# Expert rows gated as they leave PSUM and split into three bf16 parts, and the one-hot products in bf16

## The chip, the cores and the metric

One core of a Trainium2 chip runs the whole program. The time is device microseconds for one execution; lower is better. Five engines work side by side and meet through semaphores: TensorE (PE, with its weight loads PEld), VectorE (DVE), ScalarE (ACT), GpSimd (POOL) and SyncE (SP), which issues nearly all weight loads.

## The reference, cut to what matters

Two layers of a streaming encoder run on 288 rows (256 of a prompt, 32 of a sample) of width 1024. Each layer has a mixer and then a mixture of experts, which is what the change touches:

```
gates = sum over the 8 picked experts of one_hot(expert, 64) * weight       # (288, 64)
for each of 64 experts:
    hid = silu(x @ g_w) * (x @ u_w)              # 1024 -> 256
    acc = acc + gate[:, None] * (hid @ d_w)      # 256 -> 1024
x = x + gt2 * (acc + shared expert)
```

All inputs, weights and outputs are float32.

## The kernel before, in words

The kernel does not run every expert on all 288 rows. Experts are sorted by how many rows picked them, and a layer's 64 experts are packed into 30 rounds of 128 row places (`ROUNDS`, lines 54 to 70): one expert with 128 places, two with 64, two with 96 and 32, or four with 32. For a round, POOL fetches the picked rows from DRAM (L1821, `gather`), TensorE transposes them (`take`, L642; ACT and DVE copy the result out of banks 4 and 5), multiplies by the gate and up weights in two halves (`up`, L656), ACT and DVE form silu(gate) * up, TensorE transposes that (`hidden`, L670) and multiplies by the down weights (`down`, L678). The 128 x 1024 product lies in PSUM banks 0 and 1. ACT copies its left half to SBUF (L1151) and DVE its right half (L1590), into `yb`, which has two buffers.

`add` (L697) brings the rows back to their places: for each of 8 chunks of 128 columns, TensorE multiplies the chunk of `yb`, as weights, by a one-hot matrix of 128 row places x 288 rows (`onehot`, float32), in which each one is replaced by the row's gate (L1540). The result, 128 x 288 in PSUM, is multiplied by the modulation and added to `x` by DVE, in two instructions for the two row groups (L1592, recorded at line 1273). A chunk's bank (`ADD_BANKS`) is used by two chunks of a round, and banks 4 and 5 by `take` as well.

The order on each engine is written out by hand. On TensorE, loop r holds: tables of round r+3, `hidden(r-1)`, `take(r+1)`, `up(r, 0)`, `add(r-2)` chunks 0 to 3, `up(r, 1)`, `down(r-1)`, `add(r-2)` chunks 4 to 7. `take(r+1)` waits, from r = 3 on, until DVE has added chunks 4 and 5 of round r-3 (L646 and 647). On DVE, loop r holds: copy of the transposed hidden rows, row numbers and gates of round r+3, its half of `take(r+1)`, selection of round r+4, one-hot of round r-1, additions of chunks 0 to 3 of round r-2, silu * up, `rows(r-1)` (the copy at L1590), additions of chunks 4 to 7. After the last round both engines finish rounds 28 and 29 in the same manner, and nothing of another layer can be put between.

Weights come in units of 1 MB (128 x 2048 float32) through 13 slots, in a fixed order: the gate/up units of a round, then the down units of the round before. A load (L353) waits until the unit that held its slot has been used.

Of the kernel before, what the change touches and what calls it, by code (L numbers as in the profile page):

```python
# [13 lines left out]
BF16 = mybir.dt.bfloat16  # L14
ALU = mybir.AluOpType
# [128 lines left out]
def slots_of(units):  # L144
# [13 lines left out]
 proj_ps proj_ev v_ps v_ev v_ev0 pad conv hst gate_ps gate_e lru_a lru_w ya  # L158
 s_ps s_sm p_exp p_nrm pt_ps pt_sb pv_ps pv_sb out_ps out_x
 tm_ps tm_sb h2_st lg_ps zeroed score sct_ps mask picked cnt_ps pick_ps pick_sb perm perm_ps order mask_s  # L160
 rank_ps flag gate_parts sel tab_ps ig tab_e onehot
 shu_ps shu_sb shh shd_ps shd_x
 xg0 xg1 trx xta xtb up sg hd trh ht dn ya_e yb_e add_ps add_x
 ab_ps ab_act ab_sb ab_e gcum_ps gcum_e gdec
 padc cc cacc csilu lsq lss lrms qk_n gb_ps gb_e ldif lexp nmat kk_ps tk_ps tk_sb um
 y_ps y_sb z_ps xd u_ps batch ws_ps vn o_ps su_ps s_new o_sb osq oss on
# [6 lines left out]
def build(nc, t):  # L173
# [95 lines left out]

    place = [0]  # L270
    cv = carver(place)
    rows3 = cv(3, D)
    xgb, yb = cv(2, D), rows3[:, 0:2, :]
    xgT = cv(2, KC, 128)
    sel = cv(4, 3, 64).bitcast(BF16)
    silu_b, hid = cv(1, DE)[:, 0, :], cv(1, DE)[:, 0, :]
# [9 lines left out]
    keyr, tier, perm, capr, ranks = (cv(1, NE)[:, 0, :] for _ in range(5))  # L286
    keyc, tiec, rank = (cv(1, 1)[:, 0, :] for _ in range(3))
    quads, half, third = cv(1, 4)[:, 0, :], cv(1, 2)[:, 0, :], cv(1, 2)[:, 0, :]
    ids_at, onehot = cv(1, T)[:, 0, :], cv(2, T)
    rowf, rowg = cv(1, NR)[:, 0, :], cv(1, NR)[:, 0, :]  # L290
    rowi = cv(1, NR)[:, 0, :].bitcast(I32)
    gtmp, overg, over = cv(1, 12)[:, 0, :], cv(3, 1), cv(1, 1)[:, 0, :]
# [31 lines left out]
    with nc.Block() as block:  # L324
# [91 lines left out]
        def _(pe):  # L416
# [163 lines left out]
            def moe(l):  # L580
# [89 lines left out]
                def hidden(r):  # L670

                    pe.wait_ge(sem["hd"], B + r + 1)
                    pe.wait_ge(sem["tab_e"], (NR - 3) * l + min(r + 1, NR - 3))
                    for a in range(2):
                        last = tr(ps[3][:, a * 128:(a + 1) * 128], hid[:, a * 128:(a + 1) * 128], ident)
                    last.then_inc(sem["trh"], 1)

                def down(r):  # L678

                    s0, rows = ROUNDS[r]  # L680
                    width, tiles = tiles_of(rows)
                    pe.wait_ge(sem["ht"], B + r + 1)
                    if r:
                        pe.wait_ge(sem["ya_e"], B + r)
                        pe.wait_ge(sem["yb_e"], B + r)
                    for i in range(len(rows)):
                        wait_unit(pe, ("dn", l, s0 + i, 0))
                    for a in range(2):
                        for hf in range(2):
                            for p, i in enumerate(tiles):  # L690
                                w, at = tile(width, p)
                                last = mm(ps[hf][w, :], hidT[:, a, w],  # L692
                                          unit(("dn", l, s0 + i, 0))[:, a * D + hf * 512:a * D + (hf + 1) * 512],
                                          start=(a == 0), stop=(a == 1), **at)
                    last.then_inc(sem["dn"], 1)

                def add(r, c):  # L697

                    if c == 0:
                        pe.wait_ge(sem["onehot"], B + r + 1)  # L700
                        pe.wait_ge(sem["ya_e"], B + r + 1)
                        pe.wait_ge(sem["yb_e"], B + r + 1)
                    if c < 4 and r:
                        pe.wait_ge(sem["add_x"], KC * (B + r - 1) + (7, 8, 5, 6)[c])
                    if c in (2, 3):
                        pe.wait_ge(sem["xta" if c == 2 else "xtb"], B + min(r + 4, NR))
                    if c >= 4:
                        pe.wait_ge(sem["add_x"], KC * (B + r) + (3, 4, 1, 2)[c - 4])
                    mm(ps[ADD_BANKS[c]][:, 0:T], yb[:, r % 2, c * 128:(c + 1) * 128], onehot[:, r % 2, :],  # L709
                       start=True, stop=True).then_inc(sem["add_ps"], 1)  # L710

                for m in range(4):
                    shared_up(0, m)
# [43 lines left out]
                for r in range(NR):  # L757
                    if r == 0:
                        pe.wait_ge(sem["gate_parts"], l + 1)
                        pe.wait_ge(sem["ig"], B + 3)  # L760
                        for n in range(3):
                            last = table_of(n, "gates")
                        last.then_inc(sem["tab_ps"], 1)
                        pe.wait_ge(sem["shd_x"], 8 * (l + 1))
                    if r + 3 < NR:
                        pe.wait_ge(sem["sel"], B + r + 4)
                        if r:
                            pe.wait_ge(sem["tab_e"], (NR - 3) * l + r)
                        table_of(r + 3, "rows")
                        table_of(r + 3, "gates").then_inc(sem["tab_ps"], 1)  # L770
                    if r:
                        hidden(r - 1)
                    pe.wait_ge(sem["xta"], B + r + 1)
                    pe.wait_ge(sem["xtb"], B + r + 1)
                    if r + 1 < NR:
                        take(r + 1)
                    up(r, 0)
                    if r >= 2:
                        for c in range(4):
                            add(r - 2, c)  # L780
                    up(r, 1)
                    if r == 2:
                        pe.wait_ge(sem["flag"], l + 1)
                        more = pe.value_load(flagi[0:1, 0:1], min_val=0, max_val=1)
                    if r:
                        down(r - 1)
                    if r >= 2:
                        for c in range(4, KC):
                            add(r - 2, c)
# [4 lines left out]

                with pe.If(more > 0):
                    s = lambda n: sem[f"over_{n}{l}"]
                    pe.wait_ge(sem["ya_e"], B + NR)
                    pe.wait_ge(sem["yb_e"], B + NR)
                    with pe.Fori(0, NE) as e:
                        for j, (t0, P) in enumerate(TILES):  # L800
                            pe.wait_ge(s("dve"), e * 7 + (2 * j + 1))
# [190 lines left out]
        def _(act):  # L992
# [126 lines left out]
            def moe(l):  # L1119
# [27 lines left out]
                def rows(r):  # L1147
                    act.wait_ge(sem["dn"], B + r + 1)
                    if r >= 2:
                        act.wait_ge(sem["add_ps"], KC * (B + r - 1))  # L1150
                    A(yb[:, r % 2, 0:512], ps[0][:, :], ACT.Copy).then_inc(sem["ya_e"], 1)  # L1151

                take(0)
                for r in range(NR):
# [107 lines left out]
        def _(dve):  # L1262
# [160 lines left out]
            def moe(l):  # L1423
# [100 lines left out]
                def gates_of(r):  # L1524

                    n = len(ROUNDS[r][1])
                    parts = table(r)[:, 2:2 + 3 * n]
                    dve.wait_ge(sem["tab_ps"], (NR + 1) * l + (4 if r < 3 else r + 2))
                    if n > 1:
                        own_ = quads if n == 4 else half if ROUNDS[r][1] == (64, 64) else third  # L1530
                        L(tt(gtmp[:, 0:3 * n].rearrange("p (i c) -> p i c", i=n), parts.rearrange("p (i c) -> p i c", i=n),
                             own_.unsqueeze(2).broadcast_to([128, n, 3]), ALU.mult), "tab_e" if r >= 3 else None)
                        parts = gtmp[:, 0:3 * n]
                    L(V.reduce_sum(rowg[:, r:r + 1], parts, AX.X), "tab_e" if r >= 3 and n == 1 else None)

                def onehot_of(r):

                    if r >= 2:
                        dve.wait_ge(sem["add_ps"], KC * (B + r - 1))
                    ts(onehot[:, r % 2, :], ids_at, rowf[:, r:r + 1], rowg[:, r:r + 1], ALU.is_equal, ALU.mult)\  # L1540
                        .then_inc(sem["onehot"], 1)

                dve.wait_ge(sem["rank_ps"], l + 1)
# [39 lines left out]
                        dve.wait_ge(sem["dn"], B + r)  # L1583
                    V.tensor_copy(hidT, ps[3][:, 0:256].rearrange("p (a s) -> p a s", a=2)).then_inc(sem["ht"], 1)

                def rows(r):
                    dve.wait_ge(sem["dn"], B + r + 1)
                    if r >= 2:
                        dve.wait_ge(sem["add_ps"], KC * (B + r - 1))
                    V.tensor_copy(yb[:, r % 2, 512:1024], ps[1][:, :]).then_inc(sem["yb_e"], 1)  # L1590

                def add(r, c):  # L1592
                    dve.wait_ge(sem["add_ps"], KC * (B + r) + c + 1)
                    for g, (a, b) in enumerate(GROUPS):
                        (L if g else L.go)(stt(x[:, c, a:b], ps[ADD_BANKS[c]][:, a:b], mod[:, l, 40 + c, g:g + 1],
                                               x[:, c, a:b], ALU.mult, ALU.add), "add_x" if g else None)
# [6 lines left out]
                for r in range(NR):  # L1603
# [23 lines left out]
                        L(tt(tmp1, rkb, capr.unsqueeze(1).broadcast_to([128, 3, NE]), ALU.is_gt))  # L1627
                        L(tt(tmp1, tmp1, gates, ALU.mult))
                    if r:
                        rows(r - 1)  # L1630
                    if r >= 2:
                        for c in range(4, KC):
                            add(r - 2, c)
                hidden_T(NR - 1)
                onehot_of(NR - 1)
                for c in range(KC):
                    add(NR - 2, c)
                rows(NR - 1)

                with dve.If(more > 0):  # L1640
                    s = lambda n: sem[f"over_{n}{l}"]
# [346 lines left out]
```

## Time and profile before

| | |
|---|---|
| median of 3 runs | 1816.58 us (1815.54 to 1818.2) |
| span of the profiled execution | 1813.6 us |
| the profiled execution's own time | not listed beside its span; the three runs are all there is |
| busy: PE, PEld, DVE, ACT, POOL | 94%, 54%, 47%, 15%, 6% |
| chain that ended last | PE 84%, DMA 8%, DVE 4%, issue 2%, ACT 1% |
| one-hot products (L709) | 264.8 us busy, 960 instructions |
| weights of the experts | 390 loads of 1 MB |

The expert loop of the first layer lies at about 335 to 838 us of the span, that of the second at about 1297 to 1801 us. Busy time of TensorE is modelled at the ends of its pipelined matmuls, so the distance between starts says more than a duration. A DMA share of 1.00 means that all 16 DMA engines were busy all the time.

### The profile page before, as it was taken

How to read it: one execution, taken by the hardware profiler on the slowest of the kernel's cores; microseconds unless marked ns; L12 is line 12 of the kernel's file. 1: busy time of each engine (PE TensorE's matmuls, PEld its weight loads, DVE VectorE, ACT ScalarE, POOL GpSimd, SP SyncE). 2: the span in 40 equal slices, each digit the busy share in tenths (PEclk: the TensorE clock that was granted, in tenths of full speed). 3: DMA queues.
4: the chain of work that ended last, by engine and by line, in shares of the span. 5: the costliest groups of instructions: out<-in, count | busy, mean ns of one | idle time of the engine just before them, and what ended most of it. 6: DMA issues, size and time to landing. Idle time of an engine off the chain costs nothing.

```text
span 1813.6 us, 25634 instructions
## 1 busy us (share of the span) xinstructions
PE 1696.4 (94%) x9272; PEld 971.4 (54%) x9272; DVE 861.0 (47%) x2513; ACT 280.8 (15%) x645; POOL 112.4 (6%) x115
## 2 busy tenths in 40 slices
PE   5999998999999999988999888878999999999996
PEld 2664576544444444435776877756544444444443
DVE  3206425455545554435672664335445554555444
ACT  2134313100100010003112112102100010001001
POOL 0000001000000000000000322000100000000000
PEclk9999789999999999998999899779999999999998
DMA  9967853699999999994331000033889999999993
GB/s 390 335 257 298 319 209 134 228 421 419 420 419 417 409 419 420 419 406 168 124 132 70 1 1 1 3 150 121 307 338 419 419 420 411 407 419 419 420 420 135
DMA packets 81235, 528.08 MB, mean 291 GB/s; under 512 B 13104, under 2 KB 13632, under 8 KB 20400
## 3 DMA queue, kind: packets, MB, share of 16 engines
q1 hardware_dynamic: 68256, 496.14, 67.0%
q0 software_dynamic: 9024, 20.03, 3.0%
q10 hardware_dynamic: 3824, 10.20, 1.6%
q8 instruction: 78, 1.28, 0.3%
q14 instruction: 53, 0.43, 0.1%
HBM read 533.04 MB, written 5.86 MB: 297 GB/s over the span
## 4 chain that ended last, share of the span: by engine, by line
PE 84%; DMA 8%; DVE 4%; issue 2%; ACT 1%; POOL 0%; SPq 0%; ACTq 0%; DVEq 0%
PE ps L665 21%; PE ps L463 14%; PE ps L709 12%; PE ps L692 11%; DMA ring<-in_wexp 4%; DMA arena<-in_wexp 3%; PE ps L649 3%; PE ps L426 3%; PE ps L612 2%; DVE arena L1267 2%; PE ps L922 1%; PE ps L435 1%; PE ps L925 1%; PE ps L443 1%; PE ps L532 1%
## 5 line engine op out<-in xcount | busy, mean ns | idle before, releaser
L1273 DVE SCALAR_TENSOR_TENSOR x<-ps,mod,x 128x256 f32<-128x256 f32 (+1 forms) x1024 | 329.1, 363 | 189.3 <-PE ps L709 120.3
L665 PE MATMUL ps<-arena 128*32 128x512 f32 (+2 forms) x1456 | 309.1, 609 | 8.4 <-DMA arena<-in_wexp 8.3
L709 PE MATMUL ps<-arena 128*128 128x288 f32 x960 | 264.8, 417 | 6.4 <-DVE x L1273 4.2
L709 PEld LDWEIGHTS ps<-arena 128*128 128x128 f32 x960 | 172.0, 189 | 139.6 <-issue 94.2
L665 PE MATMUL ps<-ring,arena 128*64 128x512 f32 (+1 forms) x976 | 211.4, 597 | 2.1 <-DMA arena<-in_wexp 2.1
L463 PE MATMUL ps<-h,ring 128*128 128x288 f32 x768 | 196.5, 417 | 2.1 <-ACT h L1022 2.1
L463 PEld LDWEIGHTS ps<-h,ring 128*128 128x128 f32 x768 | 149.0, 195 | 45.5 <-issue 4.2
L665 PEld LDWEIGHTS ps<-arena 128*32 128x32 f32 (+2 forms) x1456 | 92.6, 128 | 150.7 <-issue 150.2
L1267 DVE TENSOR_TENSOR arena<-ps,arena 128x256 f32<-128x256 f32 (+6 forms) x153 | 56.1, 373 | 211.5 <-issue 171.6
L692 PE MATMUL ps<-ring,arena 128*64 128x512 f32 (+2 forms) x624 | 134.4, 620 | 11.2 <-DMA ring<-in_wexp 11.2
L1590 DVE COPY arena<-ps 128x512 f32<-128x512 f32 x60 | 41.5, 692 | 172.2 <-PE ps L692 167.0
L1804 POOL DMA_INDIRECT arena<-h_rows,arena x60 | 60.8, 1014 | 871.1 <-DVE arena L1270 750.4
L665 PEld LDWEIGHTS ps<-ring,arena 128*64 128x64 f32 (+1 forms) x976 | 57.4, 123 | 98.1 <-issue 98.1
L1160 ACT ACTIVATE arena<-ps 128x256 f32<-128x256 f32 x60 | 23.0, 384 | 531.0 <-PE ps L665 531.0
L692 PE MATMUL ps<-arena 128*32 128x512 f32 (+2 forms) x592 | 101.7, 595 | 1.1 <-DMA arena<-in_wexp 1.0
L692 PEld LDWEIGHTS ps<-ring,arena 128*64 128x64 f32 (+2 forms) x624 | 41.5, 133 | 95.3 <-issue 95.3
L1267 DVE TENSOR_TENSOR arena<-arena 128x384 bf16<-128x384 bf16 (+11 forms) x117 | 61.2, 535 | 44.8 <-ACT arena L1224 20.9
L1267 DVE TENSOR_TENSOR arena<-arena,ps 128x512 f32<-128x512 f32 (+3 forms) x90 | 47.9, 561 | 57.0 <-PE ps L925 44.5
L426 PE MATMUL ps<-ring,condT 128*32 128x512 f32 x384 | 57.5, 687 | 14.6 <-ACT condT L1000 8.2
L1151 ACT ACTIVATE arena<-ps 128x512 f32<-128x512 f32 x60 | 35.8, 597 | 222.3 <-PE ps L692 222.3
L463 PE MATMUL ps<-ycat,ring 128*128 128x288 f32 x256 | 66.6, 425 | 3.2 <-DVE ycat L1273 3.2
L1144 ACT ACTIVATE arena<-ps 128x512 f32<-128x512 f32 x60 | 35.8, 597 | 189.3 <-PE ps L649 189.3
(273 smaller groups left out, 1640.1 us busy)
## 6 DMA issues: line engine op xcount, KB each, us to landing
arena<-in_wexp SPq DMA_DIRECT2D x210, 1024.0 KB, 23.3
ring<-in_wexp SPq DMA_DIRECT2D x180, 1024.0 KB, 23.1
ring<-in_wmod SPq DMA_DIRECT2D x48, 1024.0 KB, 9.6
ring<-in_win SPq DMA_DIRECT2D x26, 1024.0 KB, 4.9
ring<-in_wout SPq DMA_DIRECT2D x8, 1024.0 KB, 4.8
h_rows<-arena ACTq DMA_DIRECT2D x4, 512.0 KB, 2.6
x<-in_x ACTq DMA_DIRECT2D x1, 1152.0 KB, 16.1
out_y<-h SPq DMA_DIRECT2D x2, 576.0 KB, 2.8
```

The source lines that it names most:

```text
L426: last = mm(ps[bank][32 * k:32 * k + 32, :], condT[:, 4 * q + k, :], unit(("mod", l, n, 0))[:, k * 512:(k + 1) * 512], start=(q == 0), sto ...
L463: last = mm(ps[i % 4][:, 0:T], unit(n)[:, a * 128:(a + 1) * 128], rhs[:, k, :], start=(k == 0), stop=(k == KC - 1))
L612: last = mm(ps[m][:, 0:T], w[:, k * 512 + m * 128:k * 512 + (m + 1) * 128], h[:, 4 * q + k, :], start=(q == 0 and k == 0), stop=(q == 1 an ...
L649: last = tr(ps[4 + k // 4][:, (k % 4) * 128:(k % 4 + 1) * 128], xgb[:, p, k * 128:(k + 1) * 128], ident)
L665: last = mm(ps[2][w, :], xgT[:, r % 2, 4 * q + k, w], unit(("gu", l, s0 + i, q))[:, k * 512:(k + 1) * 512], start=(q == 0 and k == 0), sto ...
L692: last = mm(ps[hf][w, :], hidT[:, a, w], unit(("dn", l, s0 + i, 0))[:, a * D + hf * 512:a * D + (hf + 1) * 512], start=(a == 0), stop=(a = ...
L709: mm(ps[ADD_BANKS[c]][:, 0:T], yb[:, r % 2, c * 128:(c + 1) * 128], onehot[:, r % 2, :], start=True, stop=True).then_inc(sem["add_ps"], 1)
L1144: A(xgT[:, r % 2, 0:4, :], ps[4][:, :].rearrange("p (k s) -> p k s", k=4), ACT.Copy)\
L1267: return V.tensor_tensor(o, a, b, op)
L1273: return V.scalar_tensor_tensor(out=o, in0=a, scalar=s, in1=b, op0=op0, op1=op1)
L1590: V.tensor_copy(yb[:, r % 2, 512:1024], ps[1][:, :]).then_inc(sem["yb_e"], 1)
L1804: return po.indirect_dma_start(dst, None, src, bass.IndirectOffsetOnAxis(ap=index, axis=0), bounds_check=bound, oob_is_err=False)
```

## The change

ACT now takes both halves of the round's product out of PSUM, multiplies each row by its gate and writes it as bf16 (`y_hi`). DVE forms what that left out, gate * product - high part, in float32 (`rest`, kept in `ycat`, which is free in this stage). ACT rounds the remainder to bf16 (the middle part), and DVE writes remainder minus middle part as bf16 (the low part). The three parts lie in `y3`, in the place of `yb`. The one-hot matrix holds plain ones in bf16, and a chunk takes three bf16 matmuls that accumulate in PSUM, where it took one float32 matmul. On DVE the remainders stand where `rows(r-1)` stood, ahead of the additions of chunks 4 to 7, and the low parts behind these. The gates of a round get a semaphore of their own (`gate`) in place of `tab_e`. `down(r)` waits for both remainders of round r-1, and `add(r, 0)` for the middle and low parts.

```diff
@@ PE: down, add
                     if r:
-                        pe.wait_ge(sem["ya_e"], B + r)
-                        pe.wait_ge(sem["yb_e"], B + r)
+                        pe.wait_ge(sem["y_rest"], 2 * (B + r))
...
                     if c == 0:
                         pe.wait_ge(sem["onehot"], B + r + 1)
-                        pe.wait_ge(sem["ya_e"], B + r + 1)
-                        pe.wait_ge(sem["yb_e"], B + r + 1)
+                        pe.wait_ge(sem["y_mid"], 2 * (B + r + 1))
+                        pe.wait_ge(sem["y_lo"], 2 * (B + r + 1))
...
-                    mm(ps[ADD_BANKS[c]][:, 0:T], yb[:, r % 2, c * 128:(c + 1) * 128], onehot[:, r % 2, :],
-                       start=True, stop=True).then_inc(sem["add_ps"], 1)
+                    for k in range(3):
+                        last = mm(ps[ADD_BANKS[c]][:, 0:T], y3[:, r % 2, k, c * 128:(c + 1) * 128], onehot[:, r % 2, :],
+                                  start=(k == 0), stop=(k == 2))
+                    last.then_inc(sem["add_ps"], 1)
@@ ACT: rows
-                    A(yb[:, r % 2, 0:512], ps[0][:, :], ACT.Copy).then_inc(sem["ya_e"], 1)
+                    act.wait_ge(sem["gate"], B + r + 1)
+                    for a in range(2):
+                        A(y3[:, r % 2, 0, a * 512:(a + 1) * 512], ps[a][:, :], ACT.Copy, scale=rowg[:, r:r + 1])\
+                            .then_inc(sem["y_hi"], 1)
+                    for a in range(2):
+                        act.wait_ge(sem["y_rest"], 2 * (B + r) + a + 1)
+                        A(y3[:, r % 2, 1, a * 512:(a + 1) * 512], rest[:, a, :], ACT.Copy).then_inc(sem["y_mid"], 1)
@@ DVE: one-hot, rows
-                    ts(onehot[:, r % 2, :], ids_at, rowf[:, r:r + 1], rowg[:, r:r + 1], ALU.is_equal, ALU.mult)\
+                    ts(onehot[:, r % 2, :], ids_at, rowf[:, r:r + 1], None, ALU.is_equal)\
                         .then_inc(sem["onehot"], 1)
...
-                def rows(r):
-                    dve.wait_ge(sem["dn"], B + r + 1)
-                    if r >= 2:
-                        dve.wait_ge(sem["add_ps"], KC * (B + r - 1))
-                    V.tensor_copy(yb[:, r % 2, 512:1024], ps[1][:, :]).then_inc(sem["yb_e"], 1)
+                def rest_of(r):
+                    for a in range(2):
+                        dve.wait_ge(sem["y_hi"], 2 * (B + r) + a + 1)
+                        stt(rest[:, a, :], ps[a][:, :], rowg[:, r:r + 1], y3[:, r % 2, 0, a * 512:(a + 1) * 512],
+                            ALU.mult, ALU.subtract).then_inc(sem["y_rest"], 1)
+
+                def low_of(r):
+                    for a in range(2):
+                        dve.wait_ge(sem["y_rest"], 2 * (B + r) + a + 1)
+                        dve.wait_ge(sem["y_mid"], 2 * (B + r) + a + 1)
+                        tt(y3[:, r % 2, 2, a * 512:(a + 1) * 512], rest[:, a, :], y3[:, r % 2, 1, a * 512:(a + 1) * 512],
+                           ALU.subtract).then_inc(sem["y_lo"], 1)
...
                     if r:
-                        rows(r - 1)
+                        rest_of(r - 1)
                     if r >= 2:
                         for c in range(4, KC):
                             add(r - 2, c)
+                    if r:
+                        low_of(r - 1)
                 hidden_T(NR - 1)
                 onehot_of(NR - 1)
                 for c in range(KC):
                     add(NR - 2, c)
-                rows(NR - 1)
+                rest_of(NR - 1)
+                low_of(NR - 1)
```

## Rows read from the trace of the kernel before

**Rows 1.** Busy time by stretch: length, PE, PEld, DVE, ACT, POOL, clock, DMA, GB/s
```profile
350.00:360.00 10.00, 10.00 (x55) 4.56 (x52) 4.14 (x12) 0.88 (x2) 0.00 (x0) 1.00 0.06 23
560.00:600.00 40.00, 40.00 (x232) 18.75 (x231) 22.24 (x68) 3.75 (x7) 2.97 (x3) 1.00 1.01 416
600.00:640.00 40.00, 39.01 (x241) 16.86 (x243) 20.08 (x62) 3.54 (x7) 1.98 (x2) 1.00 1.00 409
```

**Rows 2.** Timeline, TensorE's waits for weights: start, length, instructions [idle before, releaser]
```profile
758.44 5.34 PE L692 MATMUL ps<-ring,arena 128*32 128x512 f32 x32 [3.75 <-DMA ring<-in_wexp]
...
799.18 0.59 PE L665 MATMUL ps<-ring,arena 128*32 128x512 f32 x1 [1.06 <-DMA arena<-in_wexp]
...
809.11 6.22 PE L665 MATMUL ps<-arena 128*32 128x512 f32 x32 [4.15 <-DMA arena<-in_wexp]
...
1722.33 4.02 PE L692 MATMUL ps<-ring,arena 128*32 128x512 f32 x20 [4.19 <-DMA ring<-in_wexp]
...
1763.05 0.59 PE L665 MATMUL ps<-ring,arena 128*32 128x512 f32 x1 [1.07 <-DMA arena<-in_wexp]
...
1772.98 5.34 PE L665 MATMUL ps<-arena 128*32 128x512 f32 x32 [4.16 <-DMA arena<-in_wexp]
```

**Rows 3.** Timeline, one round in the middle of the first layer's loop
```profile
505.92 0.38 ACT L1160 ACTIVATE arena<-ps 128x256 f32<-128x256 f32 x1 [8.72 <-PE ps L665]
506.39 0.42 DVE L1267 TENSOR_TENSOR arena<-ps,arena 128x256 f32<-128x256 f32 x1 [2.84 <-issue]
...
509.23 2.21 PE L709 MATMUL ps<-arena 128*128 128x288 f32 x8
509.35 0.69 DVE L1590 COPY arena<-ps 128x512 f32<-128x512 f32 x1 [2.54 <-PE ps L692]
509.35 0.60 ACT L1151 ACTIVATE arena<-ps 128x512 f32<-128x512 f32 x1 [3.05 <-PE ps L692]
...
510.02 2.67 DVE L1273 SCALAR_TENSOR_TENSOR x<-ps,mod,x 128x256 f32<-128x256 f32 x8
...
512.02 1.04 PE L649 MATMUL ps<-cst,arena 128*128 128x128 f32 x8
...
516.57 2.21 PE L709 MATMUL ps<-arena 128*128 128x288 f32 x8
...
518.71 3.65 PE L665 MATMUL ps<-ring,arena 128*64 128x512 f32 x16
...
525.73 2.21 PE L709 MATMUL ps<-arena 128*128 128x288 f32 x8
```

**Rows 4.** Groups by line and shape: count, busy us, mean ns of one, idle before
```profile
L1273 DVE SCALAR_TENSOR_TENSOR x<-ps,mod,x 128x256 f32<-128x256 f32 x512 | 247.6, 484 | 189.3 <-PE ps L709 120.3 <-PE ps L463 49.9 <-PE ps L626 6.2
L1273 DVE SCALAR_TENSOR_TENSOR x<-ps,mod,x 128x32 f32<-128x32 f32 x512 | 123.8, 242 | 0.0
L1267 DVE TENSOR_TENSOR arena<-arena,ps 128x512 f32<-128x512 f32 x54 | 35.0, 685 | 38.1 <-PE ps L925 37.8
L1021 ACT ACTIVATE h<-h,mod 128x256 f32<-128x256 f32 x32 | 15.8, 495 | 10.8 <-DVE h L1273 10.8
```

**Rows 5.** Timeline, two bf16 matmuls in a row, and eight float32 of 512 columns
```profile
303.07 0.10 PEld L734 LDWEIGHTS ps<-arena,onesb 128*128 128x128 bf16 x1
303.10 0.25 PE L734 MATMUL ps<-arena,onesb 128*128 128x192 bf16 x1
...
303.18 0.19 PE L736 MATMUL ps<-arena,beforeb 128*128 128x64 bf16 x1
...
529.39 3.60 PE L665 MATMUL ps<-arena 128*128 128x512 f32 x8
```

**Rows 6.** Timeline, the end of the second layer's loop
```profile
1781.95 0.69 DVE L1590 COPY arena<-ps 128x512 f32<-128x512 f32 x1 [2.68 <-PE ps L692]
...
1790.39 3.64 PE L692 MATMUL ps<-ring,arena 128*32 128x512 f32 x32
...
1795.86 2.67 DVE L1273 SCALAR_TENSOR_TENSOR x<-ps,mod,x 128x256 f32<-128x256 f32 x8 [1.01 <-PE ps L709]
```

More of the change, by code:

```diff
@@ L160 @@
  tm_ps tm_sb h2_st lg_ps zeroed score sct_ps mask picked cnt_ps pick_ps pick_sb perm perm_ps order mask_s
- rank_ps flag gate_parts sel tab_ps ig tab_e onehot
+ rank_ps flag gate_parts sel tab_ps ig gate onehot
  shu_ps shu_sb shh shd_ps shd_x
- xg0 xg1 trx xta xtb up sg hd trh ht dn ya_e yb_e add_ps add_x
+ xg0 xg1 trx xta xtb up sg hd trh ht dn y_hi y_rest y_mid y_lo add_ps add_x
  ab_ps ab_act ab_sb ab_e gcum_ps gcum_e gdec
@@ L271, in build @@
     cv = carver(place)
-    rows3 = cv(3, D)
-    xgb, yb = cv(2, D), rows3[:, 0:2, :]
+    flat3 = cv(1, 3 * D)[:, 0, :]
+    rows3 = flat3.rearrange("p (j d) -> p j d", j=3)
+    y3 = flat3.bitcast(BF16).rearrange("p (b k d) -> p b k d", b=2, k=3)
+    rest = ycat[:, :, :].rearrange("p k t -> p (k t)")[:, 0:1024].rearrange("p (a n) -> p a n", a=2)
+    xgb = cv(2, D)
     xgT = cv(2, KC, 128)
@@ L288, in build @@
     quads, half, third = cv(1, 4)[:, 0, :], cv(1, 2)[:, 0, :], cv(1, 2)[:, 0, :]
-    ids_at, onehot = cv(1, T)[:, 0, :], cv(2, T)
+    ids_at, onehot = cv(1, T)[:, 0, :], cv(2, T // 2).bitcast(BF16)
     rowf, rowg = cv(1, NR)[:, 0, :], cv(1, NR)[:, 0, :]
@@ L672, in hidden @@
                     pe.wait_ge(sem["hd"], B + r + 1)
-                    pe.wait_ge(sem["tab_e"], (NR - 3) * l + min(r + 1, NR - 3))
+                    pe.wait_ge(sem["gate"], B + min(r + 4, NR))
                     for a in range(2):
@@ L767, in moe @@
                         if r:
-                            pe.wait_ge(sem["tab_e"], (NR - 3) * l + r)
+                            pe.wait_ge(sem["gate"], B + r + 3)
                         table_of(r + 3, "rows")
@@ L796, in moe @@
                     s = lambda n: sem[f"over_{n}{l}"]
-                    pe.wait_ge(sem["ya_e"], B + NR)
-                    pe.wait_ge(sem["yb_e"], B + NR)
+                    pe.wait_ge(sem["y_rest"], 2 * (B + NR))
                     with pe.Fori(0, NE) as e:
@@ L1531, in gates_of @@
                         L(tt(gtmp[:, 0:3 * n].rearrange("p (i c) -> p i c", i=n), parts.rearrange("p (i c) -> p i c", i=n),
-                             own_.unsqueeze(2).broadcast_to([128, n, 3]), ALU.mult), "tab_e" if r >= 3 else None)
+                             own_.unsqueeze(2).broadcast_to([128, n, 3]), ALU.mult))
                         parts = gtmp[:, 0:3 * n]
-                    L(V.reduce_sum(rowg[:, r:r + 1], parts, AX.X), "tab_e" if r >= 3 and n == 1 else None)
+                    L(V.reduce_sum(rowg[:, r:r + 1], parts, AX.X), "gate")
                 def onehot_of(r):
```

## The prediction

> **What bounds the kernel now.** I read the stretches first, then the waits of TensorE for weights, then one round, then the end of a layer.
>
> The stretches [rows 1] cover the expert loop (30 rounds in each of two layers). TensorE is busy in all 40 us of 560 to 600, and so are the DMA engines: share 1.01 at 416 GB/s. Both look like the bound. The waits decide it: TensorE waited for weights three times in the first layer, 3.75 + 1.06 + 4.15 = 9.0 us [rows 2], and three times in the second, 4.19 + 1.07 + 4.16 = 9.4 us. So the stream of weights sets the time at which the last gate/up weights are there (809.1 and 1773.0), and TensorE keeps up with 9 us to spare over a layer. The DMA engines stood still in one place: share 0.06 at 350 to 360 [rows 1], where all slots were full until TensorE had finished the down product of round 1. From there the stream runs nearly without a gap (409 GB/s at 600 to 640 is 1 us lost at most). A shorter round is therefore worth almost nothing; a longer one is free up to 9 us per layer; what follows the last weights counts in full.
>
> A round takes 525.73 - 509.23 = 16.50 us on TensorE [rows 3]. After the down product: four one-hot products, tables, transposes of the hidden rows, the eight transposes of `take` (512.02), the first gate/up half, four one-hot products (516.57 to 518.71, so 2.14), the second half, the next down product.
>
> **The change, part by part.**
>
> *One-hot products.* A chunk now takes 2.14/4 = 0.53 us, in two float32 instructions [rows 3]. The bf16 matmul of 192 columns is followed by the next one 303.18 - 303.10 = 0.08 us later [rows 5], 0.42 ns a column; that next one has other weights, and their load took no time of its own. 288 columns make 0.12, three make 0.36; I take 0.37. The other end is a load of 0.10 [rows 5] that hides behind nothing: 0.22 each, 0.66 per chunk. I take the first because the float32 matmuls of 512 columns, each with its own weights, also come (3.60 - 0.59)/7 = 0.43 apart (one lasts 0.59 [rows 2]), 0.84 ns a column and so twice the 0.42, with no room for a load. So four chunks fall from 2.14 to 1.48, by 0.66.
> The Trainium skill speaks against this: "TensorE: Matmul & The Clock Gate", section "Part 3: Packing small matmuls", says that a weight load overlaps running matmuls only where the row group differs, and its section "LDWEIGHTS" prices a load by its columns, 107 ns for 128. All loads here are full height, so by that rule a chunk would take an estimated 3 x (0.12 + 0.107) = 0.68. The trace's 0.43 and 0.08 do not agree with it; it is a rival below.
>
> *Leaving PSUM.* Before: one copy on ACT (0.60) beside one on DVE (0.69), both 0.12 after the down product is through (509.23 to 509.35 [rows 3]). After: ACT writes the gated high half twice, DVE makes two remainders, ACT two middle parts, DVE two low parts. ACT from PSUM, 512 wide, is 0.60 without a per-row operand; with one, 256 columns take 0.495 [rows 4] against 0.38 without [rows 3], at most 0.11 more: I take 0.68. The remainder is a scalar_tensor_tensor; 256 columns take 0.484 and 32 take 0.242, so 1.08 ns a column and 0.76 for 512 (a tensor_tensor of that size took 0.685, the lower end). The middle part, from SBUF, I put at 0.63, near the 0.60, the low one at the tensor_tensor's 0.69. From ACT to DVE a hand-over costs 506.39 - 506.30 = 0.09 [rows 3].
> Count from the end of a down product (509.23 in that round). The high halves end at 0.80 and 1.48; the remainders run from 0.89 to 1.65 and to 2.41; the middle parts, each behind its remainder, end at 2.37 and 3.13, the low parts at 3.9 at best. Before, both copies were done at 0.8.
>
> *What is queued behind the remainders.* DVE holds back the four additions of the older round until 2.41 instead of 0.79. `take` waits for two of these (chunks 4 and 5, 0.67 each, 2.67 for four [rows 3]), because its transposes reuse their banks. It started at 512.02 - 509.23 = 2.79; it now starts at 2.41 + 1.34 + 0.1 = 3.85: 1.06 later, whatever the quicker products save ahead of it. In the same round 0.66 is saved behind it. Net +0.4: a round of 16.9 us. DVE's own work grows by 2 x 0.76 + 2 x 0.69 - 0.69 = 2.2 us a round, from 22.24 x 16.5/40 = 9.2 [rows 1], and still fits; the one-hot, now without the gate, costs at most what it did.
> Over a layer: 26 loops with the wait (r = 3 to 28) x 1.06 = 27.6, less 28 x 0.66 = 18.5, less 0.6 once in the last loop, which has no `take`: TensorE reaches the last gate/up half some 8.5 us later. The spare time was 9.0 and 9.4. So the waits for weights hide it, just, and I put it at 0. Its bounds: -0.9, where a shorter wait spares some of the lower clock that follows it (the last half took 6.22 and 5.34 against 3.65 in [rows 3]), and +5, where a round is 0.2 longer than I think and nothing covers that any more.
>
> *Restart of the stream.* Round 2 has four one-hot products ahead of the down product that frees the slots: 0.6 us earlier in each layer, and all weights with it: -0.6.
>
> *The end of a layer.* Nothing covers it. Second layer [rows 6], from the end of the down product of round 28 (1781.95 - 0.12 = 1781.83): the additions of round 27 end at 2.41 + 2.67 = 5.1, then DVE makes the low parts of round 28 (to 6.5), copies the hidden rows and writes the one-hot (0.7 together), and round 28's additions start at 7.15. Their products need those low parts, and the sixth of them, for its bank, the fourth addition: 7.15 + 2.67 + 0.1. The last down product follows three chunks later, at 11.0 instead of 1790.39 - 1781.83 = 8.56: +2.5. It ends 3.64 later, at 1794.03 before, and the first addition came 1.83 after that: 0.8 for the copies, 0.53 for a product, 0.5 for two hand-overs. Now 3.9 + 0.37 + 0.5 = 4.8: +3.0. About 0.3 is saved inside the last eight additions, whose products run further ahead. Sum +5.2 per layer (bounds: 4.3 with the short durations, 6.5 with a tenth more on each).
>
> **Sum.** Per layer 5.2 - 0.6 + 0 = 4.6; two layers 9.2. The span is 1813.6 and the profiled execution's own time isn't given; the median of 1816.6 has 3 us around the span, which the change leaves alone. 1816.6 + 9.2 = 1826.
>
> **Rivals.**
> 1. *Loads of bf16 weights are exposed* (0.66 a chunk). Per round 0.5 more between the halves and the same 1.06: 26 x 1.56 = 40, less 9 spare, plus 5.4 at the end: +36 per layer, 1889. For it: no bf16 run of this width is in the trace. Against: the 0.08. 8%. (With the 107 ns of the Trainium skill's "LDWEIGHTS" section, named above, the same estimate would be 1893.)
> 2. *The hand-overs are dearer* (remainder 0.90, high 0.75): `take` starts 0.4 later still, 26 x 0.4 = 10 more, of which 1 is covered; the end costs 6.5. About +12 to +15 per layer: 1840 to 1847. 14%.
> 3. *The end is cheaper*, because the parts run closer together or the slow clock goes at both ends: +1 per layer, 1819. 11%.
> 4. *The other side: TensorE is the bound after all.* Place: `take`. If DVE had chunks 4 and 5 added before TensorE asks (at 2.2), a round would shrink by 1.3; if the stream then had speed left, 27 x 1.3 x 2 = 70 less 10 at the ends: 1757. It decides from the point at which the stream runs over 420 GB/s. For it: TensorE has no idle slice. Against: the share of 1.01, and DVE's 2.41. If only the first half holds, the stream gives back 0.6 and 1 us and the ends still cost: no gain. 5%.
>
> **How the numbers follow.** My forecast has 62%, with its own range 1821 to 1834. The range 1819 to 1842 takes in most of rivals 2 and 3 and leaves out 1 and 4 and the far ends: some 20%. A measurement of this kernel tells 0.2%, 3.6 us, from no change. Faster: rival 4, 5%. Same: rival 3 and a little of the forecast, 13%. Slower: 82%.
>
> **What would show it.** The three bf16 matmuls of a chunk 0.12 apart; `take` waiting for an addition of DVE, 1 us in each round from the third on; rounds of 16.9 us; the waits for weights in the late rounds shorter, the DMA share still 1.01; and 4.8 us from the last down product's end to the first addition. Rounds under 16.3 us, or last weights over 2 us earlier or later than before, would make it wrong.

## The result and the profile after

The changed kernel takes 1831.26 us (median of four runs, 1830.61 to 1832.65), the kernel before 1817.39 in the runs beside it (1815.54 to 1822.15). The ratio is 1.0077, 95% interval [1.0062, 1.0092]: 13.9 us slower. The forecast was 1826, in a range of 1819 to 1842. The profiled span is 1829.6 against 1813.6.

Busy time by stretch of the changed kernel, columns as in [rows 1]:

```profile
560.00:600.00 40.00, 36.22 (x238) 16.66 (x237) 24.23 (x67) 9.54 (x16) 1.98 (x2) 1.00 0.98 398
600.00:640.00 40.00, 37.52 (x261) 16.15 (x260) 26.88 (x77) 7.62 (x13) 2.98 (x3) 1.00 1.00 403
1540.00:1580.00 40.00, 37.53 (x244) 16.14 (x242) 26.26 (x76) 7.01 (x12) 2.98 (x3) 1.00 0.95 380
```

The third of these stretches in the kernel before:

```profile
1540.00:1580.00 40.00, 40.00 (x264) 18.29 (x263) 22.63 (x71) 3.75 (x7) 2.97 (x3) 1.00 1.01 407
```

TensorE, busy in all 40 us of 560 to 600 before, now is for 36, and the DMA engines carry 380 to 403 GB/s here where they carried 407 to 416. Over longer stretches the stream lost less: 415 GB/s over 380 to 740 (before 418), 412 over 1340 to 1700 (before 417). What TensorE waits for (engine, line, releaser: us in total, times, longest):

```profile
PE ps L652 <- DVE x L1282: 67.2, 52, 1.8
PE ps L712 <- DVE arena L1276: 19.2, 6, 4.6
...
PE ps L668 <- DMA arena<-in_wexp: 7.8, 2, 4.7
```

The first row is new: `take` waits for additions of DVE in 26 rounds of each layer, 1.3 us each time. The second is nearly all (17.3) in the ends of the layers. The third is what is left of the waits for weights. In the kernel before, the two largest rows of these held 21.6 us in eight places, two places more than [rows 2] shows:

```profile
PE ps L692 <- DMA ring<-in_wexp: 11.2, 4, 4.2
PE ps L665 <- DMA arena<-in_wexp: 10.4, 4, 4.2
```

One round of the changed kernel, timeline of all engines, beside [rows 3]:

```profile
511.95 1.34 PEld L712 LDWEIGHTS ps<-arena 128*128 128x128 bf16 x12 [0.81 <-issue]
511.95 1.64 PE L712 MATMUL ps<-arena 128*128 128x288 bf16 x12
512.07 1.27 ACT L1156 ACTIVATE arena<-ps,arena 128x512 bf16<-128x512 f32 x2 [3.05 <-PE ps L694]
512.79 1.41 DVE L1282 SCALAR_TENSOR_TENSOR ycat<-ps,arena 128x512 f32<-128x512 f32 x2 [3.26 <-ACT arena L1156]
513.57 1.29 ACT L1160 ACTIVATE arena<-ycat 128x512 bf16<-128x512 f32 x2 [0.24 <-DVE ycat L1282]
514.12 2.67 DVE L1282 SCALAR_TENSOR_TENSOR x<-ps,mod,x 128x256 f32<-128x256 f32 x8
515.57 1.06 PE L652 MATMUL ps<-cst,arena 128*128 128x128 f32 x8 [1.23 <-DVE x L1282]
516.82 1.29 DVE L1276 TENSOR_TENSOR arena<-ycat,arena 128x512 bf16<-128x512 f32 x2
...
520.15 1.64 PE L712 MATMUL ps<-arena 128*128 128x288 bf16 x12
...
521.72 3.65 PE L668 MATMUL ps<-ring,arena 128*64 128x512 f32 x16
...
528.74 1.64 PE L712 MATMUL ps<-arena 128*128 128x288 bf16 x12
```

The chain can be read downwards: high halves on ACT, remainders on DVE, then the additions, and 1.45 us into these `take`, 515.57 - 511.95 = 3.62 after the down product (2.79 before). The round lasts 528.74 - 511.95 = 16.79. Groups by line and shape (count, busy us, mean ns, idle before):

```profile
L1156 ACT ACTIVATE arena<-ps,arena 128x512 bf16<-128x512 f32 x120 | 76.0, 684 | 210.0 <-PE ps L694 210.0
L1160 ACT ACTIVATE arena<-ycat 128x512 bf16<-128x512 f32 x120 | 75.6, 630 | 16.3 <-DVE ycat L1282 14.6
...
L1282 DVE SCALAR_TENSOR_TENSOR ycat<-ps,arena 128x512 f32<-128x512 f32 x120 | 84.6, 746 | 200.9 <-ACT arena L1156 200.9
L1276 DVE TENSOR_TENSOR arena<-ycat,arena 128x512 bf16<-128x512 f32 x120 | 77.8, 689 | 2.3
```

The end of the second layer, timeline, beside [rows 6]:

```profile
1786.79 3.65 PE L694 MATMUL ps<-ring,arena 128*64 128x512 f32 x16
...
1792.53 2.67 DVE L1282 SCALAR_TENSOR_TENSOR x<-ps,mod,x 128x256 f32<-128x256 f32 x8
1795.23 1.29 DVE L1276 TENSOR_TENSOR arena<-ycat,arena 128x512 bf16<-128x512 f32 x2
...
1796.79 5.86 PE L712 MATMUL ps<-arena 128*128 128x288 bf16 x24 [4.55 <-DVE arena L1276]
1802.58 3.64 PE L694 MATMUL ps<-ring,arena 128*32 128x512 f32 x32
...
1810.43 5.86 PE L712 MATMUL ps<-arena 128*128 128x288 bf16 x24 [4.21 <-DVE arena L1276]
1811.35 2.87 DVE L1282 SCALAR_TENSOR_TENSOR x<-ps,mod,x 128x256 f32<-128x256 f32 x8 [1.40 <-PE ps L712]
...
1814.56 2.76 DVE L1282 SCALAR_TENSOR_TENSOR x<-ps,mod,x 128x256 f32<-128x256 f32 x8 [0.34 <-PE ps L712]
```

The same end in the kernel before starts and finishes with these two lines:

```profile
1778.25 3.65 PE L692 MATMUL ps<-ring,arena 128*64 128x512 f32 x16
...
1798.77 2.68 DVE L1273 SCALAR_TENSOR_TENSOR x<-ps,mod,x 128x256 f32<-128x256 f32 x8 [0.24 <-PE ps L709]
```

From the first instruction's start to the last one's end that is 1801.45 - 1778.25 = 23.20 us, and in the changed kernel 1817.32 - 1786.79 = 30.53. TensorE stands 4.55 and 4.21 us for the low parts, and behind each gap 24 bf16 products take 5.86 us, where the round above has twelve in 1.57 (520.15 to 521.72). The stretches of that end (third number from the right: granted clock) show why:

```profile
1794.00:1796.00 2.00, 0.00 (x0) 0.00 (x0) 1.93 (x6) 0.00 (x0) 0.00 (x0) 0.84 0.06 25
1796.00:1802.00 6.00, 5.13 (x21) 2.81 (x22) 4.71 (x14) 0.00 (x0) 0.00 (x0) 0.50 0.00 0
...
1808.00:1810.00 2.00, 0.00 (x0) 0.00 (x0) 1.84 (x3) 1.12 (x2) 0.00 (x0) 0.75 0.00 0
1810.00:1816.00 6.00, 5.49 (x23) 3.02 (x24) 3.85 (x12) 2.26 (x6) 0.00 (x0) 0.51 0.02 4
```

The clock fell in each gap to 0.50 (1.2 of 2.4 GHz) and stayed there while the products ran. The kernel before, in the same place, kept it:

```profile
1782.00:1790.00 8.00, 6.51 (x25) 4.24 (x26) 7.49 (x22) 0.55 (x1) 0.00 (x0) 1.00 0.05 23
...
1794.00:1800.00 6.00, 4.30 (x20) 2.87 (x17) 4.45 (x13) 2.81 (x6) 0.00 (x0) 1.00 0.01 3
```

Where the time went can be read from three instructions of each layer: the first gate/up product of round 2, the down product of round 28, and the last addition's end. "Loop" is from the first to the second, "end" from the second to the third (first layer / second layer, us, one profiled execution of each kernel; the last column is the sum over both layers less that of the kernel before).

| kernel | loop | end | against before |
|---|---|---|---|
| before | 468.79 / 469.24 | 23.20 / 23.20 | |
| changed | 469.35 / 469.98 | 30.48 / 30.53 | +15.9 |
| additions first | 468.19 / 468.70 | 28.42 / 29.58 | +10.5 |
| TensorE kept busy at the ends | 469.38 / 469.89 | 28.18 / 28.53 | +11.6 |
| both | 468.05 / 468.82 | 28.08 / 28.66 | +9.2 |
| float32 in the last two rounds | 469.04 / 470.01 | 23.13 / 23.13 | +0.9 |
| the same, additions first | 468.20 / 468.90 | 24.04 / 24.74 | +1.5 |
| high part three times | 466.40 / 468.85 | 22.45 / 22.46 | -4.3 |
| gating alone | 468.63 / 469.54 | 23.21 / 23.21 | +0.2 |

So of the changed kernel's 15.9 us the ends hold 14.6 (7.3 per layer) and the loops 1.3; the rest of the program is level in these two executions (spans 16.0 apart). The lower rows are kernels of the experiments below; in some of their traces the rest is not level, as the last section shows. The medians are 13.9 apart because the execution of before that was traced is a fast one: with the 1.8 us that lie around the span of the changed kernel (1831.36 less 1829.6) it took some 1815.4, 2 below the median.

### The profile page after: what moved, and what is told of

It reads as the page before. It is cut to its first block, busy times and chain, and to the rows that moved or that the text cites. A ratio compares the mean times of both kernels' runs of the same rounds, so it can differ in the third digit from the quotient of the medians.

```text
span 1829.6 us, 27018 instructions
## 1 busy us (share of the span) xinstructions
PE 1646.0 (90%) x9752; PEld 929.6 (51%) x9752; DVE 970.4 (53%) x2693; ACT 396.4 (22%) x825; POOL 112.3 (6%) x115
## 3 DMA queue, kind: packets, MB, share of 16 engines
q8 instruction: 82, 1.34, 0.3%
HBM read 533.04 MB, written 5.86 MB: 295 GB/s over the span
## 4 chain that ended last, share of the span: by engine, by line
PE 78%; DVE 11%; DMA 4%; ACT 3%; issue 3%; POOL 0%; SPq 0%; DVEq 0%; ACTq 0%
PE ps L668 22%; PE ps L466 14%; PE ps L694 11%; PE ps L712 5%; DVE ycat L1282 4%; PE ps L652 3%; DVE x L1282 3%; PE ps L429 3%; DVE arena L1276 2%; DMA arena<-in_wexp 2%; ACT arena L1156 2%; PE ps L615 2%; PE ps L438 1%; PE ps L925 1%; PE ps L928 1%
## 5 line engine op out<-in xcount | busy, mean ns | idle before, releaser
L712 PE MATMUL ps<-arena 128*128 128x288 bf16 x1440 | 207.5, 295 | 19.6 <-DVE arena L1276 19.2
L712 PEld LDWEIGHTS ps<-arena 128*128 128x128 bf16 x1440 | 133.9, 99 | 150.4 <-issue 106.1
L1282 DVE SCALAR_TENSOR_TENSOR ycat<-ps,arena 128x512 f32<-128x512 f32 x120 | 84.6, 746 | 200.9 <-ACT arena L1156 200.9
L652 PE MATMUL ps<-cst,arena 128*128 128x128 f32 x480 | 63.8, 276 | 67.2 <-DVE x L1282 67.2
L1156 ACT ACTIVATE arena<-ps,arena 128x512 bf16<-128x512 f32 x120 | 76.0, 684 | 210.0 <-PE ps L694 210.0
L652 PEld LDWEIGHTS ps<-cst,arena 128*128 128x128 f32 x480 | 51.8, 141 | 78.3 <-issue 78.0
L1160 ACT ACTIVATE arena<-ycat 128x512 bf16<-128x512 f32 x120 | 75.6, 630 | 16.3 <-DVE ycat L1282 14.6
L1276 DVE TENSOR_TENSOR arena<-ycat,arena 128x512 bf16<-128x512 f32 x120 | 77.8, 689 | 2.3
```

The source lines that it names most:

```text
L652: last = tr(ps[4 + k // 4][:, (k % 4) * 128:(k % 4 + 1) * 128], xgb[:, p, k * 128:(k + 1) * 128], ident)
L712: last = mm(ps[ADD_BANKS[c]][:, 0:T], y3[:, r % 2, k, c * 128:(c + 1) * 128], onehot[:, r % 2, :], start=(k == 0), stop=(k == 2))
L1156: A(y3[:, r % 2, 0, a * 512:(a + 1) * 512], ps[a][:, :], ACT.Copy, scale=rowg[:, r:r + 1])\
L1160: A(y3[:, r % 2, 1, a * 512:(a + 1) * 512], rest[:, a, :], ACT.Copy).then_inc(sem["y_mid"], 1)
L1276: return V.tensor_tensor(o, a, b, op)
```

## The experiments

My theory was that the ends cost 7.3 per layer, 5.2 of it from the longer chain of parts and 2.1 from the lower clock, and that the loops are almost hidden by the weights. The rivals: that the loop's `take` waits carry the loss, or that it lies in the gating or in the bf16 products themselves. All ratios are to the kernel before on the same chip.

**Additions first.** DVE makes the additions of chunks 4 to 7 before remainder and low part:

```
-                    if r:
-                        rest_of(r - 1)
                     if r >= 2:
                         for c in range(4, KC):
                             add(r - 2, c)
                     if r:
+                        rest_of(r - 1)
                         low_of(r - 1)
```

> DVE makes the four additions of chunks 4 to 7 before the remainders, in every round; the rest is the changed kernel. Theory (the remainders hold back the additions, these hold back take, rounds of 16.8 us starve the weight stream in the middle of each loop, and the end costs 7.3 us a layer): take's waits for an addition fall from 67 us to under 10, rounds take about 15.6 us where weights are there, the last gate/up weights come 1 to 1.5 us earlier in each layer, the end stays as it is: 2 to 3 us less than the changed kernel, 1.006 of before. Rival (take's waits are hidden behind the weights altogether, all of the loss is at the end): no difference to the changed kernel, 1.0077. Rival (the order inside a round also sets the end): more than 6 us less.

Measured: 1827.07, ratio 1.0053 [1.0036, 1.0069], 4.2 us below the changed kernel where 2 to 3 were expected. The `take` waits are gone from the list, and TensorE waits for weights instead:

```profile
PE ps L668 <- DMA arena<-in_wexp: 18.0, 6, 3.6
...
PE ps L694 <- DMA ring<-in_wexp: 16.2, 8, 5.1
```

Its stream, in two of the stretches shown above, is full again:

```profile
560.00:600.00 40.00, 40.00 (x271) 16.54 (x270) 25.93 (x73) 7.17 (x13) 2.96 (x3) 1.00 1.02 419
...
1540.00:1580.00 40.00, 39.94 (x295) 17.65 (x292) 26.79 (x72) 9.80 (x17) 1.98 (x2) 1.00 1.02 419
```

A round where weights don't hold it takes 15.49 us there (522.09 to 537.58).

By the table the loops gain 1.2 and 1.3 and end 0.6 and 0.5 before those of the kernel before: the late additions held up `take`, with it the products that free the slots, and starved the stream. The ends, which were expected to stay as they are, gained 2.1 and 0.9 too. Their gaps are as long as before (3.98 to 4.56), since DVE has the same work ahead of the low parts, in another order; but in this execution the low clock behind three of them lasted about half as long as in the changed kernel, and behind the fourth, the second of the first layer, it did not come at all:

```profile
838.74 1.63 PE L712 MATMUL ps<-arena 128*128 128x288 bf16 x12 [3.98 <-DVE arena L1276]
```

**TensorE kept busy at the ends.** In each of the two gaps, four float32 products of 512 columns into a bank that nobody reads:

```
                 hidden(NR - 1)
+                for _ in range(4):
+                    mm(ps[2][:, :], ident, cst[:, 0:512], start=True, stop=True)
                 for c in range(KC):
                     add(NR - 2, c)
                 down(NR - 1)
 ...
+                for _ in range(4):
+                    mm(ps[2][:, :], ident, cst[:, 0:512], start=True, stop=True)
                 for c in range(KC):
                     add(NR - 1, c)
```

> The changed kernel, with four float32 matmuls of 512 columns (constants into a PSUM bank that nobody reads then) put into each of the two gaps of 4 to 4.6 us in which TensorE waits for the low parts at the end of a layer. Theory (TensorE's granted clock falls to 0.5 in these gaps, so that the one-hot products behind them take 0.73 us a chunk instead of 0.37): granted clock 1.0 there, the products 0.12 us apart, the end of each layer shorter by about 2 us: 4 us less than the changed kernel, 1.0055 of before. Rival (the additions of DVE, 0.67 us a chunk, set the pace of the end whatever the clock): under 1 us less, 1.0075.

Measured: 1826.33, ratio 1.0046 [1.0030, 1.0062]. The second layer's end:

```profile
1789.39 3.60 PE L796 MATMUL ps<-cst 128*128 128x512 f32 x8
1794.10 1.63 PE L712 MATMUL ps<-arena 128*128 128x288 bf16 x12 [1.11 <-DVE arena L1280]
...
1806.67 1.63 PE L712 MATMUL ps<-arena 128*128 128x288 bf16 x12
```

Twelve products take 1.63 again and the clock is 1.00 from 1787 to 1811. The `take` waits stay at 67.2 us. The ends fell from 30.5 to 28.2 and 28.5. So the clock is worth 2.0 to 2.3 per layer, and what is left over the kernel before, 28.36 - 23.20 = 5.2, is the longer chain. The added products delay the end by little: in the first gap TensorE still waits 1.11 for the low parts, and behind the second one of this layer the products of the chunks start 4.42 after the down product's end, 4.21 in the changed kernel.

**High part three times.** Left out: remainders, middle and low parts; the three products of a chunk all read the high part:

```
-                        last = mm(ps[ADD_BANKS[c]][:, 0:T], y3[:, r % 2, k, ...], onehot[:, r % 2, :],
+                        last = mm(ps[ADD_BANKS[c]][:, 0:T], y3[:, r % 2, 0, ...], onehot[:, r % 2, :],
...
-                    if r:
-                        rest_of(r - 1)
...
-                        low_of(r - 1)
```

> Leaves out the remainders, middle and low parts: the three bf16 products of a chunk all take the high part (so what is added is three times the high part). TensorE's work is that of the changed kernel, the chain of four steps is gone. Theory (the products themselves are cheap, the chain is the price): no waits of take for additions, last weights about 0.6 us earlier than before in each layer, end of a layer within 1 us of before: 1814 to 1816, ratio 0.998 to 1.000. Rival (three bf16 products with three weight loads cost more than one float32 product): ratio over 1.004.

Measured: 1817.60, ratio 0.9985 [0.9972, 0.9998], 1.6 above the expected times with the ratio in its range. With the bf16 products in place and the chain of parts gone the loss is gone: by the table loops and ends together are 4.3 us shorter than in the kernel before, so three bf16 products per chunk cost nothing. TensorE waits for weights 61 us (four rows: 21.5, 14.7, 13.9 and 11.2).

**Gating alone.** Rows are gated on leaving PSUM (one instruction on ACT, one on DVE) and stay float32, one product per chunk:

```
-                        A(y3[:, r % 2, 0, a * 512:(a + 1) * 512], ps[a][:, :], ACT.Copy, scale=rowg[:, r:r + 1])
+                    A(yb[:, r % 2, 0:512], ps[0][:, :], ACT.Copy, scale=rowg[:, r:r + 1]).then_inc(sem["y_hi"], 1)
...
+                    ts(yb[:, r % 2, 512:1024], ps[1][:, :], rowg[:, r:r + 1], None, ALU.mult).then_inc(sem["y_rest"], 1)
```

> One part of the change alone: rows are gated when they leave PSUM (ACT with a per-row scale, DVE with a per-row scalar), and the one-hot holds plain ones; products stay float32, one per chunk, no split. Both theories: 0.08 us more per copy, hidden in the loop, 0.1 to 0.2 us at each end: ratio 1.000 within 0.001. If gating itself were the price: over 1.003.

Measured: 1817.80, ratio 1.0000 [0.9986, 1.0013]. The gate costs 0.09 an instruction on ACT (0.60 in [rows 3]) and is hidden:

```profile
L1155 ACT ACTIVATE arena<-ps,arena 128x512 f32<-128x512 f32 x60 | 41.2, 688 | 220.1 <-PE ps L695 220.1
```

**Float32 in the last two rounds.** Rounds 28 and 29 of a layer are copied, gated and multiplied as before, the other 28 stay split:

```
                 def add(r, c):
+                    if r >= NSP:                                   # NSP = NR - 2
+                        mm(ps[ADD_BANKS[c]][:, 0:T], yf[:, r % 2, c * 128:(c + 1) * 128], onehotf[:, r % 2, :],
+                           start=True, stop=True).then_inc(sem["add_ps"], 1)
+                        return
...
                 def rest_of(r):
+                    if r >= NSP:
...
+                        V.tensor_copy(yf[:, r % 2, 512:1024], ps[1][:, :]).then_inc(sem["yb_e"], 1)
+                        return
```

> The last two rounds of a layer (28 and 29) are handled as in the kernel before (rows copied from PSUM in float32, one-hot with the gate, one float32 product per chunk), rounds 0 to 27 as in the changed kernel. Theory (the loss is mostly at the ends of the two layers, 2 x 7.3 = 14.6 us by the traces, against which the loop stands with about -1 to +1): from down(28) on both layers go as before; 1831.3 - 14.6 = 1817 plus what stays in the loop, 1816 to 1820, ratio 0.999 to 1.001. Rival (the loop's longer rounds cost the time and the end would be hidden by something later): no change against the changed kernel, ratio 1.006 or more.

Measured: 1822.36, ratio 1.0010 [0.9995, 1.0024]; the median lies 2.4 above the expected range. The ends behaved as expected (23.13, the kernel before 23.20) and the loops stood at +1.0 together, with the `take` waits still at 67.2 us: nearly all of the loss of the changed kernel sits in its ends. The profiled execution is 7.1 longer than that of before, and a stretch that no edit touches holds all of it: from one table load of ACT to another in the attention of the second layer it took 1194.08 - 996.42 = 197.66,

```profile
996.42 1.28 ACT L1263 ACT_TABLE_LOAD   x1
...
1194.08 1.28 ACT L1281 ACT_TABLE_LOAD   x1 [9.65 <-PE ps L997]
```

against 1187.69 - 998.04 = 189.65 in the kernel before:

```profile
998.04 1.28 ACT L1235 ACT_TABLE_LOAD   x1
...
1187.69 1.28 ACT L1253 ACT_TABLE_LOAD   x1 [9.61 <-PE ps L978]
```

**The same with the additions first.** Both edits together.

> The same, and VectorE makes the additions of chunks 4 to 7 before it makes remainder and low part, as in the run with that order alone (there 4.4 us below the changed kernel). Theory (two separate losses: ends 14.6 us; late additions that hold up the eight transposes and with that the freeing of weight slots, some 2 x 2 us): they add up, 1831.3 - 14.6 - 4.4 = 1812, with the restart of the stream 0.6 us earlier in each layer as the only thing left against the kernel before: 1812 to 1816, ratio 0.997 to 0.999. Rival (the order gains only at the end, nothing in the loop): the same as with the float32 ends alone, 1816 to 1820.

Measured: 1815.84, ratio 0.9990 [0.9977, 1.0002]: inside the expected range, 6.5 below the run without the other order. By the traces that difference is not the order's: the loops gain 0.8 and 1.1, the ends lose 0.9 and 1.6 (the copy of round 28 now stands behind the additions), and the attention stretch took 187.2 here against 197.7. The expected sum holds, but not as its proof. This is the best of the kernels that compute everything, and it cannot be told from the kernel before.

**Remainders twice.** Each remainder is made twice, the first time into columns that nobody reads:

```
                     for a in range(2):
                         dve.wait_ge(sem["y_hi"], 2 * (B + r) + a + 1)
+                        stt(more_[:, a, :], ps[a][:, :], rowg[:, r:r + 1], y3[:, r % 2, 0, a * 512:(a + 1) * 512],
+                            ALU.mult, ALU.subtract)
                         stt(rest[:, a, :], ps[a][:, :], rowg[:, r:r + 1], ...
```

> Each remainder is computed twice (the first into columns nobody reads): 1.5 us more of VectorE in each round, ahead of the additions that the transposes wait for. Theory (a round is now just at the pace of the weights, 7.8 to 9 us of spare per layer are all there is): the round goes from 16.8 to about 18.2, 27 rounds x 1.5 = 40 us per layer, of which the 7.8 us of waits for weights still hide some 8: +32 per layer and 1.5 to 3 at each end, so 1895 to 1905, ratio 1.043 to 1.049. Rival (the additions' delay is hidden by the stream): only the ends move, 1834 to 1838, ratio 1.009 to 1.012.

Measured: 1952.25, ratio 1.0730 [1.0705, 1.0756]. That is 121 us above the changed kernel, where 64 to 74 were expected. The direction is the theory's and the rival is out; the ends grew by 1.6 each, as expected, but a round took 19.3 (26 rounds, 347.74 to 849.21), not 18.2. `take` in two rounds that follow each other, and the gate/up half behind it:

```profile
559.71 1.12 PE L653 MATMUL ps<-cst,arena 128*128 128x128 f32 x8 [2.55 <-DVE x L1283]
560.62 5.29 PE L669 MATMUL ps<-arena 128*128 128x512 f32 x8
...
579.26 1.06 PE L653 MATMUL ps<-cst,arena 128*128 128x128 f32 x8 [2.54 <-DVE x L1283]
```

Two gaps of one length; after the first eight products of 512 columns took 5.29, not 3.60. The stretches behind the two gaps:

```profile
561.00:563.00 2.00, 2.00 (x3) 0.66 (x2) 1.93 (x6) 0.46 (x1) 0.00 (x0) 0.50 1.03 434
...
581.00:583.00 2.00, 2.00 (x12) 0.69 (x10) 1.86 (x8) 0.00 (x0) 0.00 (x0) 1.00 0.13 53
```

The clock fell to 0.50 behind the first gap and not behind the second. Of the 26 rounds 17 last 19.5 to 20.0 and 8 some 18.2. The low clock comes in 17 of them too. So 1.3 a round is the longer wait and the rest, 1.6 in two of three rounds, the clock: the theory left it out, as the prediction had.

**Additions first and TensorE kept busy.** Both single edits.

> All rounds split in bf16, with both single edits together: additions of chunks 4 to 7 ahead of remainder and low part, and four float32 products of 512 columns without use in each of the two gaps of TensorE at the end of a layer. Theory (two separate losses): the gains of the single runs add up, 1831.3 - 4.4 - 5 = 1822, ratio 1.002 to 1.003. Rival (both single edits gained at the same place, the end): no better than the better one of them, ratio 1.0045.

Measured: 1825.65, ratio 1.0047 [1.0031, 1.0062]. The gains do not add up, and the rival's number came out: the times do not tell this kernel from the busy TensorE alone. The traces do (+9.2 against +11.6), and the table shows why the gains don't add up. The loops gain the full 1.3 and 1.2, and the ends stand at 28.1 and 28.7 as with the busy TensorE alone, because additions first had already got part of the clock back there. So the rival is right for the ends, where 3.0 of the 5.4 us that additions first gained by the table lie, and wrong for the loops.

This kernel, with the full clock at the ends and the stream not starved, is the case that the prediction had worked out: -0.6 and +5.2 per layer, 9.2 in all. By the table it costs -0.7, -0.4, +4.9 and +5.5: 9.2.

## Why the prediction was right, and what it missed

- *The weights are the bound.* Right. With rounds of 15.5 us (additions first) the stream ran at 419 GB/s as before, TensorE waited, and the loops got only 0.6 and 0.5 shorter than before; so rival 4 is out. The waits for weights were longer than the prediction read, though: [rows 2] leaves out 0.62 and 0.99 us in the first layer and 2.62 in the second (at 372.92, 638.86 and 1337.44), so they were 10.6 and 12.0, not 9.0 and 9.4.
- *A chunk falls to 0.37.* Right: (1.64 - 0.295)/11 = 0.122 between two products, with 0.295 the mean duration of one. Rival 1 is out: twelve loads (1.34) lie inside twelve products (1.64). The sentence of the Trainium skill that spoke for it, in "TensorE: Matmul & The Clock Gate", section "Part 3: Packing small matmuls", does not agree with these loads, which are full height and hidden all the same.
- *The durations on leaving PSUM.* Right: 0.68, 0.75, 0.63, 0.69 against 0.68, 0.76, 0.63, 0.69. So rival 2 is out; that the time went towards it has another cause.
- *`take` 1.06 later, the round 16.9.* Nearly: 0.83 later, rounds of 16.79 shown and 16.87 on average (26 rounds, 346.68 to 785.4).
- *Hidden by the spare time, at 0, and -0.6 from the restart.* The restart came: from the first gate/up product of round 2 to the down product of round 1 it was 356.39 - 347.68 = 8.71, before 355.76 - 346.48 = 9.28. But by the down product of round 28 each layer is 0.6 and 0.7 late: the term "0" was 1.2 to 1.3, inside its bounds of -0.9 to +5. Not because the spare ran out, waits for weights of 4.7 and 3.1 us are still there; a later TensorE frees slots later, and the stream lost speed in the middle of the loop (380 to 403 GB/s). Additions first is the test of that: without the waits of `take` the stream carried 419 GB/s and the loops got 1.2 and 1.3 back. In the second layer a low clock behind one `take` (last section) lengthened one round by some 1.6 as well; how much of that layer's loss it is stays open.
- *The end of a layer, +5.2.* This is the step that failed, and in size alone: it measured +7.3, outside the bounds of 4.3 to 6.5. That the total lies in its range all the same owes to the room that it left for longer rounds (+5 a layer), of which 1.2 to 1.3 was used. The order of events was as forecast, and at full clock the chain costs just 5.2. The prediction reckoned every product behind the gap at the speed of the loop (0.12), and the two gaps it added itself, 4.55 and 4.21 us, made the clock fall to 0.50, so that they ran 0.24 apart: the last down product started at 1802.58 - 1790.37 = 12.2 after the one before it ended, not 11.0, the first addition came 5.1, not 4.8, after its end, and the last eight additions took 0.4 more than before (1817.32 - 1811.35 against 1801.45 - 1795.86) where 0.3 was to be saved. The upper bound of 6.5 allowed for a tenth on each duration and not for the clock.
- *Rival 3* counted on the low clock going away at both ends. It came instead.

The sum was 9.2; the runs have 13.9 and the traces 15.9: 9.2 + 2 x 2.1 (clock at the ends) + 2 x 1.25 (stream starved) = 15.9, and the 2 us between the two are those by which the traced execution of before lies below its median (above).

## What to carry to other kernels

A wait that an edit puts on TensorE costs more than its own length: look in the traces what granted clock followed gaps of that length, and price what runs behind it at either level. Spare time read from the last waits of a loop is not all there to spend, since the engine that runs late also frees the buffers late. And before a difference of a few us between two kernels is explained, compare a stretch that neither touches.

## What was not expected of the hardware

A gap of 2.55 us on TensorE brought the clock from 1.00 to 0.50 in one round and one of 2.54 left it alone in the next (remainders twice). Other lengths do not settle it either. In the changed kernel the gaps before `take`, 1.23 us in most rounds, left the clock at 1.00 in every round of the first layer, but one of 1.25 in the second (`take` at 1367.49) was followed by 0.50 from 1368.7 to 1372.1, and that round took 18.49 us instead of 16.8 to 17.0. The gaps of 3.98 to 5.87 at the ends of the changed kernel, of additions first and of remainders twice were followed by 0.50 in eleven cases of twelve, for times of different length. The twelfth is the gap of 3.98 shown for additions first; one of the same length at the same place in the changed kernel was followed by 0.50 from 839.6 to 846.4. What decides between them stays open.

The attention of the second layer took from 187.2 to 197.7 us in executions of kernels that are the same there, table load to table load, at granted clocks in its middle (1120 to 1160) of 0.56 in the longest and 0.70 in the shortest. That stretch of the kernel with float32 in the last two rounds (columns as above, the clock third from the right):

```profile
1120.00:1160.00 40.00, 33.87 (x344) 29.35 (x343) 12.78 (x43) 7.33 (x21) 4.96 (x11) 0.56 0.01 3
```

And of the same kernel with the additions first:

```profile
1120.00:1160.00 40.00, 32.06 (x365) 28.55 (x364) 13.31 (x43) 8.00 (x21) 5.27 (x11) 0.70 0.01 3
```

In additions first it took 196.1 and in high part three times 196.4, against 189.65 in the kernel before; that is about what those two traces have over the sums of the table. The clock does not order the lengths throughout: high part three times had 0.53 there. The times of the kernel with float32 in the last two rounds spread from 1815.5 to 1824.8. That this stretch spreads them is likely and not shown, since only one execution of each kernel was traced.
